# Feed-forward of the third layer in two phases, with the residual of the last two layers held by token rows

### What does this kernel compute?

```python
def second_block(x, ...):
    for layer in range(DEPTH_2):                      # 2 layers
        h = rmsnorm(x, norm_mix_g[layer])
        if layer % 2 == 0:
            mix = retention_nsa_mixer(h, even_w_in, even_w_out, ...)
        else:
            mix = hgrn2_mixer(h, odd_w_in, odd_w_out, ...)
        x = x + mix
        h = rmsnorm(x, norm_ffn_g[layer])
        x = x + swiglu(h, ffn_w1[layer], ffn_w3[layer], ffn_w2[layer])
    return rmsnorm(x, final_norm_g)

def swiglu(h, w1, w3, w2):
    return (jax.nn.silu(h @ w1) * (h @ w3)) @ w2

def hgrn2_mixer(h, w_in, w_out, norm_g, lb):
    qp, fp, ip, gp = _split(h @ w_in, ODD_SIZES)      # 4 x 1024 columns: q, f, value, gate
    ...
    return (o * sigmoid(gp)) @ w_out
```

### What does the change do?

The residual of the last two layers is turned to token rows once, in the first chunk of layer 0's mixer (`turn_to_rows`). The output projections of both mixers write token rows. The blocks for the feed-forward's input are turned back, multiplied by the gain on the way out of PSUM (`turn_gained`), and the norm's sum comes from ACT's accumulator on the rows. Layer 0's feed-forward takes the two phases that layer 1's had. At its end the rows are normalised token half by token half, turned (`turn_mixed`) and gained, and the last mixer begins with a value chunk, the second token half first. In step 0 of each feed-forward `P7` moves ahead of `P6`, into a PSUM bank of its own. The diff, cut to its core:

```diff
--- before.py
+++ after.py
@@ -87,18 +87,26 @@
 RET_SCORES_AT, RET_OUT_AT, RET_SSQ_AT = (19, 23), (21, 25), (23, 26)
 RET_OUT_BANK, RET_SSQ_BANK = (4, 2), (4, 3)
 
-OIN_ORDER = [4, 0, 5, 1, 6, 2, 7, 3] + list(range(8, 16))
+OIN_ORDER = [8, 4, 0, 5, 1, 6, 2, 7, 3] + list(range(9, 16))
 HG_STEPS = LEVELS + 2
...
@@ -707,16 +719,6 @@
                 for k in (2 * q, 2 * q + 1):
                     mm = nc.tensor.matmul(bank[6][:, 0:T], ones, sq[:, k * T:(k + 1) * T],
                                           start=(k == first_square(i)), stop=(k == KT - 1))
-                if q == 3:
-                    mm.then_inc(S.ssq_ready, 1)
-
-            def column_sums(i, q):
-
-                squares_here(i, q)
-                for k in (2 * q, 2 * q + 1):
-                    for a in range(TT):
-                        mm = nc.tensor.matmul(bank[7][:, a:a + 1], sq[:, k * T + a * P:k * T + (a + 1) * P], ones[:, 0:1],
-                                              start=(k == first_square(i) and a == 0), stop=(k == KT - 1), skip_group_check=True)
                 if q == 3:
                     mm.then_inc(S.ssq_ready, 1)
@@ -1101,6 +1103,28 @@
                 sum_squares(1, q)
             keep_busy(5, bank[7])
 
+            def turn_to_rows(q):
+
+                pe.wait_ge(S.x_ready, 8 + q + 1)
+                for k in (2 * q, 2 * q + 1):
+                    for a in range(TT):
+                        mm = nc.tensor.transpose(bank[2 + 2 * (k // 4) + a][:, (k % 4) * P:(k % 4 + 1) * P],
+                                                 xT[:, k * T + a * P:k * T + (a + 1) * P], ident)
+                if q % 2:
+                    mm.then_inc(S.tok_turned, 1)
+
+            def turn_gained(layer, j):
+
+                pe.wait_ge(S.proj_saved, 30 + 20 * layer + j + 1)
+                if j >= 2:
+                    for sem, base in zip((S.g_ready, S.h_ready), gained_at(layer)):
+                        pe.wait_ge(sem, base + j - 1)
+                for k in (2 * j, 2 * j + 1):
+                    for a in range(TT):
+                        mm = nc.tensor.transpose(bank[GAIN_HOME[j % 2] + k % 2][:, a * P:(a + 1) * P],
+                                                 x_rows[:, a, k * P:(k + 1) * P], ident)
+                mm.then_inc(S.x_turned, 1)
@@ -1124,6 +1148,8 @@
                             pe.wait_ge(S.g_ready, k + 1)
                         if i == 1 and half == 0:
                             pe.wait_ge(S.h_ready, KT + k + 1)
+                        if i == 0 and half == 0 and k % 2 == 0 and k:
+                            turn_to_rows(k // 2 - 1)
...
@@ -1133,6 +1159,7 @@
                 elif i == 0:
                     for q in (2, 3):
                         sum_squares(2, q)
...
-                                                  skip_group_check=True)
+                            mm = nc.tensor.matmul(bank[0][:, a * T:(a + 1) * T], mixT[:, k * T + a * P:k * T + (a + 1) * P],
+                                                  w[:, k, :], start=(a == 0 and k == 4), stop=(k == 3), skip_group_check=True)
                 mm.then_inc(S.chunk_done, 1)
 
             even_out_first()
             for j in range(1, 4):
-                project(C_EOUT + j, 30 + j, mixT, "columns")
-                if j == 3:
-                    column_sums(3, 2)
+                project(C_EOUT + j, 30 + j, mixT, "rows")
+                turn_gained(0, j - 1)
 
             def ffn(first, layer):
                 n = first
@@ -1324,17 +1350,6 @@
                                                      ffn_tok[a][:, k * P:(k + 1) * P], ident)
                     mm.then_inc(S.turned, 1)
 
-                def turn_x_back():
-
-                    for half in range(2):
-                        for k in range(4 * half, 4 * half + 4):
-                            if k % 2 == 0:
-                                pe.wait_ge(S.proj_saved, 50 + k // 2 + 1)
-                            for a in range(TT):
-                                mm = nc.tensor.transpose(bank[2 - 2 * half + a][:, (k % 4) * P:(k % 4 + 1) * P],
-                                                         xT[:, k * T + a * P:k * T + (a + 1) * P], ident)
-                        mm.then_inc(S.tok_turned, 1)
-
...
                         return mm
...
                     def p1():
                         arrived(n)
                         if i >= 1:
                             pe.wait_ge(S.ffn_silu, 2 * s - 1)
-                        product(homes[0], x_blocks[:, 0:4, 0:P], wa[:, 0:4, :], True,
-                                None if i else lambda k: pe.wait_ge(S.g_ready, KT * (1 + 2 * layer) + k + 1)) \
-                            .then_inc(S.ffn_part, 1)
+                            product(homes[0], x_blocks[:, 0:4, 0:P], wa[:, 0:4, :], True).then_inc(S.ffn_part, 1)
+                            return
+                        product(homes[0], x_blocks[:, 0:4, 0:P], wa[:, 0:4, :], True, gain_here, (0, 1))
+                        turn_gained(layer, 3)
+                        product(homes[0], x_blocks[:, 0:4, 0:P], wa[:, 0:4, :], True, gain_here, (2, 3)).then_inc(S.ffn_part, 1)
 
                     def p2():
-                        pe.wait_ge(S.ffn_kept, s + 1)
+                        pe.wait_ge(S.ffn_kept, kept_at(s))
                         product(homes[0], x_blocks[:, 4:8, 0:P], wa[:, 4:8, :], False) \
                             .then_inc(S.ffn_part, 1)
 
                     def p3():
                         arrived(n + 1)
                         pe.wait_ge(S.ffn_sum, sum_at(s, "c22"))
+                        if i == 0:
+                            pe.wait_ge(S.ffn_split, mixed_at(layer, 4))
                         for k in range(4):
                             mm = nc.tensor.matmul(homes[2], ffn_x[3][:, k, :], wb[:, 4 + k, :], start=False, stop=(k == 3),
                                                   skip_group_check=True)
@@ -1386,56 +1408,31 @@
                     def p6():
                         pe.wait_ge(S.ffn_split, split_at(s, "T2"))
                         if i == 0:
-                            pe.wait_ge(S.ffn_split, mixed_at(layer, 4))
+                            pe.wait_ge(S.ffn_split, mixed_at(layer, 3))
                         else:
                             pe.wait_ge(S.ffn_sum, sum_at(s - 1, "c21"))
                         product(homes[1], ffn_x[1], split[1], True).then_inc(S.ffn_part, 1)
 
                     def p7():
                         pe.wait_ge(S.ffn_split, split_at(s, "T3"))
+                        if i == 0:
+                            pe.wait_ge(S.ffn_split, mixed_at(layer, 1))
+                            product(bank[0][:, 0:T], ffn_x[2], split[2], True).then_inc(S.ffn_part, 1)
+                            return
                         pe.wait_ge(S.ffn_sum, sum_at(s, "u2"))
                         product(homes[1], ffn_x[2], split[2], False).then_inc(S.ffn_part, 1)
 
                     p1()
                     if i == 0:
-                        column_sums(3 + 2 * layer, 3)
-                        if layer == 1:
-                            turn_x_back()
+                        p7()
                     p6()
                     p5()
                     if i >= 1:
-                        if i == 1:
-                            pe.wait_ge(S.root_ready, 4 + 2 * layer)
                         turn_hidden(i - 1)
-                    p7()
+                        p7()
                     p2()
                     p4()
-                def down(i):
...
-
-                                mm = nc.tensor.matmul(bank[j // 2][:, (j % 2) * T:(j % 2 + 1) * T],
-                                                      w[:, k, j * P:(j + 1) * P], ffn_h[i % 2][:, k, :],
-                                                      start=(i == 0 and k == 0 and j % 2 == 0), stop=False,
-                                                      skip_group_check=True)
-                        mm.then_inc(S.chunk_done, 1)
...
                     for c in range(FFN_STEPS - DOWN_LAST):
@@ -1470,50 +1466,56 @@
                                 turn_hidden(FFN_STEPS - 1)
                         mm.then_inc(S.chunk_done, 1)
                     for name, part in LAST_PRODUCTS:
+                        if layer == 0 and part.start == 256:
+                            turn_mixed(1)
                         for c in range(FFN_STEPS - DOWN_LAST, FFN_STEPS):
                             mm = down_product(c, name, part)
+                            if part.start == 256 and c < FFN_STEPS - 1:
+                                mm.then_inc(S.chunk_done, 1)
                         mm.then_inc(S.ffn_part, 1)
 
-                for i in range(FFN_STEPS + 1):
-                    if i < FFN_STEPS:
-                        products(i)
-                        n += 2
-                    if i >= 1 and layer == 0:
-                        down(i - 1)
-                        n += 1
-                if layer == 1:
```

(288 more changed lines are left out.)

263 lines of the change are left out of this document (81 added, 182 removed).

### Where does the old version spend its time?

The page is one execution under the profiler, slowest core; times in us unless marked ns, Lnnn a source line. Parts: engine busy times, 40 slices in busy tenths (PEclk is TensorE's granted clock), DMA queues, the critical chain, the costliest instruction groups (busy, mean ns, idle before and its releaser), DMA issues.

```text
span 1962.3 us, 25835 instructions
## 1 busy us (share of the span) xinstructions
PE 1898.1 (97%) x9961; PEld 1175.2 (60%) x9962; DVE 632.1 (32%) x1175; ACT 359.4 (18%) x768; POOL 41.5 (2%) x60
## 2 busy tenths in 40 slices
PE   8999999999999999999999999999999999999998
PEld 6877544333334443443333337888888899888864
DVE  2451411011011111111011013455434267555564
ACT  2232211111011111111011113441100121211111
POOL 2200000000000000000000001000000000000000
PEclk9999999999999999999999999999999999999999
DMA  9959699999989979999999999324445543345430
GB/s 365 303 195 410 261 397 421 422 422 422 422 333 418 422 309 421 422 422 422 422 421 422 421 405 282 108 87 149 158 165 163 159 129 108 108 126 162 165 116 22
DMA packets 156463, 564.47 MB, mean 288 GB/s; under 512 B 10766, under 2 KB 93992, under 8 KB 101872
## 3 DMA queue, kind: packets, MB, share of 16 engines
q1 hardware_dynamic: 153312, 554.96, 72.9%
q0 software_dynamic: 2336, 7.87, 1.3%
q10 hardware_dynamic: 752, 0.75, 0.1%
HBM read 562.49 MB, written 1.05 MB: 287 GB/s over the span
## 4 chain that ended last, share of the span: by engine, by line
PE 80%; DMA 13%; SPq 4%; DVE 2%; issue 1%; ACT 1%; ACTq 0%; DVEq 0%
PE psum L985 16%; DMA ring<-in_w_dram 12%; PE psum L1349 11%; PE psum L1013 9%; PE psum L1508 6%; PE psum L1130 5%; SPq L504 4%; PE psum L1426 4%; PE psum L741 3%; PE psum L1459 3%; PE psum L808 3%; PE psum L956 3%; PE psum L972 2%; PE psum L1370 2%; PE psum L1529 1%; PE psum L994 1%
## 5 line engine op out<-in xcount | busy, mean ns | idle before, releaser
L985 PE MATMUL psum<-ring,arena 128*64 128x512 f32 x2176 | 490.4, 596 | 37.4 <-DMA ring<-in_w_dram 37.4
L985 PEld LDWEIGHTS psum<-ring,arena 128*64 128x64 f32 x2176 | 152.2, 137 | 367.9 <-issue 254.1
L2307 DVE TENSOR_SCALAR arena<-psum 128x512 f32<-128x512 f32 x34 | 23.5, 692 | 725.7 <-PE psum L994 725.7
L1013 PE MATMUL psum<-ring,arena 128*64 128x512 f32 x1088 | 241.2, 595 | 3.9 <-ACT arena L1729 0.7
L1013 PEld LDWEIGHTS psum<-ring,arena 128*64 128x64 f32 x1088 | 77.5, 137 | 145.0 <-issue 144.1
L1349 PE MATMUL psum<-arena,mixT 128*128 128x256 f32 x528 | 121.0, 379 | 1.7 <-DVE arena L2580 0.9
L1725 ACT ACTIVATE arena<-arena 128x512 f32<-128x512 f32 x34 | 21.4, 630 | 545.8 <-DVE arena L2307 545.8
L1349 PEld LDWEIGHTS psum<-arena,mixT 128*128 128x128 f32 x528 | 98.6, 190 | 14.4 <-DVE arena L2496 1.1
L1349 PE MATMUL psum<-ring,hT 128*128 128x256 f32 x352 | 83.3, 379 | 0.0
L1508 PE MATMUL psum<-hT,ring 128*128 128x256 f32 x352 | 79.1, 379 | 0.0
L956 PE MATMUL psum<-arena 128*128 128x128 f32 x544 | 75.1, 281 | 0.0
(11 more groups left out here) (492 smaller groups left out, 2127.8 us busy)
## 6 DMA issues: line engine op xcount, KB each, us to landing
ring<-in_w_dram SPq DMA_DIRECT2D x384, 1024.0 KB, 22.7
ring<-in_ffn_w_dram SPq DMA_DIRECT2D x66, 1024.0 KB, 5.3
ring<-in_w_ada_dram SPq DMA_DIRECT2D x16, 1024.0 KB, 10.2
ring<-in_odd_w_in_dram SPq DMA_DIRECT2D x16, 1024.0 KB, 5.6
ring<-in_even_w_in_dram SPq DMA_DIRECT2D x13, 1024.0 KB, 12.8
ring<-in_w_in_dram SPq DMA_DIRECT2D x12, 1024.0 KB, 35.4
ring<-in_ada_blocks_dram SPq DMA_DIRECT2D x8, 1024.0 KB, 16.8
ring<-in_w_out_dram SPq DMA_DIRECT2D x4, 1024.0 KB, 14.3
```

The costliest lines, as they stand in the source:

```text
L985: mm = nc.tensor.matmul(bank[4 + q][64 * h:64 * h + 64, :], xg[:, k, SLOTS * r:SLOTS * (r + 1)], ring[(C_MOE + k) % RING][:, (2 * h + q) * ...
L1013: mm = nc.tensor.matmul(bank[7][64 * h:64 * h + 64, :], act_T[:, at:at + 64], w[:, k, 512 * h:512 * h + 512], start=(f == 0), stop=(f == 7))
```

### How long did it take before?

| | |
|---|---|
| time, median of 3 runs | 1966.56 us (1963.53 to 1967.56) |
| profiled execution, own time | 1964.13 us |
| its span | 1962.3 us, granted clock 0.999 |
| busy TensorE (PE) | 1898.1 us, 97% |
| busy DVE / ACT | 632.1 us, 32% / 359.4 us, 18% |
| chain that ended last | PE 80%, DMA 13%, SP queue 4%, DVE 2% |

### What happened to the run time?

Faster: a run takes 0.62% less time than it did.

The changed kernel takes 1954.34 us (1953.24 to 1957.57, 5 runs); the kernel before takes 1966.56 us beside it. The ratio is 0.9938, 95% interval 0.9926 to 0.995: 12.2 us faster, where 8.1 us were forecast. The direction held, and the time lies at the lower end of the range.

A forecast was written before the change was run, and what follows sets the result against it. TensorE, almost without gaps, was taken to bound the last two layers: net work -9.4 us, new waits +1.5 and +0.7, P7's wait -0.9, sum -8.1 us. Predicted 1958.3 us, range 1954 to 1963.

The forecast's parts named there:

- 9.8 us from counted records: Layer 0's down chunks: seven block products take 6.02 us each where plain ones take 6.91, so eleven chunks save 9.8 us.
- 64 added transposes (7.1 us): TensorE gains 16 transposes for the rows, 32 for gained blocks, 16 for normalised rows, at 1.8 us per 16.
- norm sums and a turn back that go (6.7 us): Removed: four groups of column sums (3.2 us), the layer-norm sum of layer 0's output (1.7), 16 turn-back transposes (1.8).
- The 16 transposes in the first chunk of layer 0's mixer: Transposes that turn the residual to token rows, counted as added TensorE work at 1.8 us per 16.
- Moving P7 gives back its 0.9 us wait on u2: In the feed-forward's up steps, moving P7 was to remove its wait on u2, saving 0.9 us.
- 1.5 us left: At layer 0's end, the wait for the token half's norm chain, mostly hidden by the other half's matmuls, costs 1.5 us.
- The 0.7 us where layer 0 goes from up to down: A new TensorE wait of 0.7 us between the up and down phases of layer 0's feed-forward.
- The rival that DVE falls behind: DVE lags TensorE by about 0.7 us in each of 18 halves, costing 13 us, near 1971 us; chance of slower 0.05.

### Why the forecast held, and which terms were off

**The main cause.** The gain is TensorE work left out: layer 0's down projection takes seven block products per chunk in place of eight. A chunk takes 6.02 us, where the plain one took 6.91, and eleven chunks give 9.8 of the 12.2 us. With only that undone, the plain product written into the same token rows in the same second phase, the kernel took 1963.5 us in place of 1954.3, and its down phase was 9.41 us longer. The seven products need DVE's sums of blocks beside them, and these stayed hidden. This step of the prediction, 9.8 us from counted records, was right, and so was its ground: TensorE had almost no idle time in these stages, so records left out shorten the program by their own duration. The measured 12.2 us are above the 8.1 us of the forecast's sum (which gives 1958.5 us; the forecast said 1958.3), and 1954.34 us lies only 0.3 us inside the forecast's lower bound of 1954: the main term held, and the terms below were off, nearly all to the same side.

**What pays for the rows.** The prediction set 64 added transposes (7.1 us) against norm sums and a turn back that go (6.7 us). The two output projections are each 0.5 us longer for it, and layer 1's feed-forward is 2.35 us shorter. The 16 transposes in the first chunk of layer 0's mixer were mis-sized: not 1.8 us, but 0.84 us for the whole stage. TensorE waited in that chunk for its input before (two waits on ACT inside the stage, 1.36 us) and now waits 0.77 us, so 0.6 us of the transposes ran in time that was idle; this is read from the two traces, and the remaining 0.4 us is not traced to one place.

**"Moving P7 gives back its 0.9 us wait on u2": the wrong cause, and too little.** P7 is one of the seven block products of an up step, and u2 a sum that DVE must take from P7's PSUM bank before P7 adds to it. The wait stood in step 1, and P7 is moved only in step 0. Before, DVE made four weight sums of 1.22 us one behind the other in step 1 and then the add of u2 (L2580 before); the changed kernel has for layer 0 the order that layer 1 had, in which that add (L2609 after) stands between the second and the third sum. Step 1 before, from the third sum on, and after, from the second:

```profile
1369.51 1.22 DVE L2494 TENSOR_TENSOR arena<-ring 128x1024 f32<-128x1024 f32 x1
1370.64 1.22 DVE L2496 TENSOR_TENSOR arena<-ring,arena 128x1024 f32<-128x1024 f32 x1
...
1371.78 0.42 DVE L2580 TENSOR_TENSOR arena<-psum,arena 128x256 f32<-128x256 f32 x1
...
1372.34 1.97 PE L1349 MATMUL psum<-arena,mixT 128*128 128x256 f32 x8 [0.91 <-DVE arena L2580]
```

```profile
1369.53 1.23 DVE L2563 TENSOR_TENSOR arena<-ring,arena 128x1024 f32<-128x1024 f32 x1
...
1370.67 0.42 DVE L2609 TENSOR_TENSOR arena<-psum,arena 128x256 f32<-128x256 f32 x1
1371.01 1.22 DVE L2566 TENSOR_TENSOR arena<-ring 128x1024 f32<-128x1024 f32 x1
```

With the four sums put ahead of the add again, the wait of 0.9 us came back, in nine steps (the kernel before, with down chunks between its steps, had it in one), and the kernel took 1963.0 us. So it was luck that the forecast wait went away: another part of the change removed it. What P7's move in step 0 does is to cover DVE's sums of input blocks: with it undone TensorE waited 1.3 us at P6, the next product, in each of the two layers, and had no wait on u2 in step 1. Before, it waited 0.8 us for these sums in layer 0, a wait that the forecast left out. Together the first two steps of layer 0 lost about 2.2 us of waits (13.97 to 12.53 us and 13.67 to 12.53 us, with 0.8 us of column sums gone from the first and 0.4 us of transposes added), where 0.9 was forecast.

**"1.5 us left" at the end of layer 0: mis-sized.** The prediction put 1.5 us for what is left of the wait for the norm, with no row behind it. TensorE lost 0.18 us before the mixer's first record and about 0.2 us between its two token halves. The half that is finished first has its norm done while TensorE multiplies the last products of the other, and the mixer's first 12 records then cover the sum, root and scaling of the other. With both halves turned after the last product the kernel took 1959.2 us, and in its profiled execution TensorE stood idle for 3.56 us and its granted clock fell from 1.00 to 0.50. The Trainium skill, TensorE: Matmul & The Clock Gate, "What's actually happening", says that the throttled state is the default and that activity releases it; that trace agrees in this place, with 0.50 behind the idle time and 1.00 before it, but it also has 0.50 at 1222 to 1224 us with TensorE busy throughout.

**The 0.7 us where layer 0 goes from up to down** was near: 0.56 us of idle time, as in layer 1.

**The tail was left out of the sum** and gave 0.73 us. Before, a DVE instruction with two SBUF inputs that scales by the final gain met a GpSimd multiply and took 1.61 us, and the last add waited behind it until 1956.77 us, 0.8 us after TensorE's last product. The change also swaps the two: now the add goes first, at 1945.65 us, and the DVE instruction starts as the GpSimd one ends, at 1945.99 us, and takes 0.74 us. No run swapped these two alone, so this is read from two traces.

**The rival that DVE falls behind** did not come about: DVE is busy 42.5 of 68 us in layer 0's down phase and 96 of 151 us in the last mixer, and no wait of TensorE on it shows in the two. Where DVE came close is the order of its sums in the up steps: with the four sums ahead of the add, TensorE waited 0.9 us in each of nine steps.

Sum of the misses: about 1.3 us at the first steps, 1.1 at the end of the layer, 1.0 at the row transposes and 0.7 in the tail make 4.1 us. They are read from the two profiled executions, whose touched part differs by 12.4 us, 4.3 more than the forecast's 8.1; the medians differ by 12.2.

### What carries over to other kernels?

Where the matrix engine has no gaps, count its records: that part of the forecast was exact to 0.1 us per chunk. It holds as long as the engines beside it keep up, which the traces showed here for the down phase. Before a wait in the profile is credited to an edit, find the step that it stands in and what the releasing engine did just before: here it was the place of one add among four long ones. Cut a norm between two stages by token halves, so that one half's matmuls cover the other half's chain; what an idle matrix engine loses can be more than the wait, as the low clock behind it in one profiled execution shows.

### What did the runs show of the hardware?

In one profiled execution an idle time of 3.56 us on TensorE was followed by a granted clock of 0.50 (1.2 GHz) over the next rows up to 1573 us, which cost 2.8 us beside the wait. In another, idle times of 0.9 us, nine in one stage, left it at 1.00, 2.4 GHz (each step's other products kept 1.73 us per eight records of 256 columns). The first of these executions also has 0.50 at 1222 to 1224 us, with TensorE busy throughout, so a low clock is no proof of an idle time before it.

A DVE instruction on 128x512 floats with two SBUF inputs took 1.61 us beside a GpSimd multiply that began 0.2 us earlier, and 0.74 to 0.75 us without one; an add on DVE with one input in PSUM kept its 0.42 us during such a multiply. The Trainium skill, SBUF — State Buffer, "Who interferes with whom", says that a DVE instruction with two SBUF inputs contends with a GpSimd instruction that reads SBUF and that one with at most one SBUF input, outside the two-port performance modes, does not; both traces agree, with 1.61 us before and 0.42 us after.
